# One expert stage, its slot lookup: four products over 128 columns of a one-hot table in place of eight over 64-column halves

## The edit

For each of the four blocks of 128 tokens the lookup is one product over all 128 columns of the one-hot table instead of one product for each half of 64 columns. The same result is written to the same 128 partitions. A call has four products (eight records) in place of eight (sixteen records); there are 99 calls, three before the loops and one in each of the 96 turns.

```diff
     def slots_of(pe, q):
         pe.wait_ge(s["oh"], q + 1)
         pe.wait_ge(s["ix"], q)
         for t in range(4):
-            for c in range(2):
-                mm = pe.matmul(ps[64 * c:64 * c + 64, 6, 0:5], onehot[:, t, 64 * c:64 * c + 64], pick[:, t, :],
-                               start=(t == 0), stop=(t == 3))
+            mm = pe.matmul(ps[:, 6, 0:5], onehot[:, t, :], pick[:, t, :], start=(t == 0), stop=(t == 3))
         mm.then_inc(s["im"], 1)
```

## The program it belongs to

```python
def _swiglu(x, wg, wu, wd):
    return (jax.nn.silu(x @ wg) * (x @ wu)) @ wd

def _moe(h, router_w, router_b, wg, wu, wd, sg, su, sd):
    ...
    order = jnp.argsort(flat_e)
    e_sorted, tok_sorted, gate_sorted = flat_e[order], flat_tok[order], flat_gate[order]
    ...
    tok_buf = jnp.zeros((n_blocks * MOE_BLOCK,), jnp.int32).at[dest].set(tok_sorted).reshape(n_blocks, MOE_BLOCK)
    gate_buf = jnp.zeros((n_blocks * MOE_BLOCK,), jnp.float32).at[dest].set(gate_sorted).reshape(n_blocks, MOE_BLOCK)
    ...
    def step(out, inp):
        tok, gw, e = inp
        y = _swiglu(h[tok], wg[e], wu[e], wd[e]) * gw[:, None].astype(h.dtype)
        return out.at[tok].add(y), None
```

## Baseline

| what | value |
|---|---|
| median of 3 runs | 3502.94 us (3496.05 to 16319.56) |
| profiled execution, its time | 3504.17 us |
| profiled execution, its span | 3502.4 us |
| TensorE granted clock, mean | 0.969 |
| PE busy | 3213.4 us, 92% |
| PEld busy | 2127.4 us, 61% |
| VectorE, ScalarE, GpSimd busy | 42%, 28%, 24% |
| line 3782 on the chain that ended last | 1% of the span |
| experts' weight transfers on that chain | 2% of the span |

### One profiled run, no edit

How to read it: one execution, slowest core, us unless ns; L and a number is a source line. 1 busy time by engine, 2 the same in 40 slices (tenths; PEclk the granted TensorE clock), 3 DMA queues, 4 the chain that set the end, 5 groups by cost and what they waited for, 6 DMA issues and landing times. The chain is left out here.

```text
span 3502.4 us, 65401 instructions
## 1 busy us (share of the span) xinstructions
PE 3213.4 (92%) x26090; PEld 2127.4 (61%) x26090; DVE 1474.5 (42%) x3013; ACT 993.8 (28%) x2009; POOL 839.8 (24%) x765
## 2 busy tenths in 40 slices
PE   7999999999999999999999577769988899999987
PEld 3467555555555687787854366645775465666643
DVE  2325533345222554345357734444455333333324
ACT  3113322221011433222124255444322122222212
POOL 2202322225210024335401000004311233333320
PEclk9999999999999999999999699989999999999999
DMA  5610244212211004532211000001102799999997
GB/s 213 215 53 14 73 165 160 96 60 78 66 45 42 25 25 170 219 128 102 79 62 35 1 4 4 4 33 48 61 29 82 264 363 349 359 362 359 350 392 291
DMA packets 87709, 479.79 MB, mean 137 GB/s; under 512 B 16626, under 2 KB 20594, under 8 KB 41280
## 3 DMA queue, kind: packets, MB, share of 16 engines
q1 hardware_dynamic: 71792, 442.84, 34.1%
q0 software_dynamic: 15696, 33.79, 3.0%
HBM read 463.72 MB, written 29.36 MB: 141 GB/s over the span
## 5 line engine op out<-in xcount | busy, mean ns | idle before, releaser
L1039 PE MATMUL psum<-arena 128*128 128x384 f32 (+1 forms) x2464 | 674.7, 434 | 6.1 <-ACT arena L612 4.9
L1039 PEld LDWEIGHTS psum<-arena 128*128 128x128 f32 x2464 | 463.6, 189 | 221.6 <-issue 22.7
L870 PE MATMUL psum<-arena 128*128 128x256 f32 (+1 forms) x1904 | 512.2, 431 | 21.7 <-PEq L3378 9.2
L870 PEld LDWEIGHTS psum<-arena 128*128 128x128 f32 x1904 | 363.7, 191 | 170.7 <-issue 26.3
L3901 PE MATMUL psum<-arena 128*64 128x256 f32 x3072 | 352.5, 378 | 14.9 <-DMA arena<-exp_w_in 14.2
L3901 PEld LDWEIGHTS psum<-arena 128*64 128x64 f32 x3072 | 232.7, 134 | 159.5 <-issue 53.3
L465 POOL TENSOR_TENSOR arena<-arena 128x512 f32<-128x512 f32 x74 | 98.3, 1329 | 897.6 <-POOLq L2043 266.2
L1167 DVE SCALAR_TENSOR_TENSOR arena<-arena 128x511 f32<-128x511 f32 (+1 forms) x264 | 177.0, 712 | 138.4 <-ACT arena L1145 135.3
L474 POOL TENSOR_TENSOR arena<-arena 128x512 f32<-128x512 f32 (+1 forms) x82 | 125.0, 1525 | 447.0 <-PE psum L1039 245.6
L1117 ACT ACTIVATE arena<-psum 128x384 f32<-128x384 f32 (+1 forms) x176 | 76.4, 436 | 510.4 <-PE psum L1039 510.1
L2749 ACT ACTIVATE arena<-psum 128x256 f32<-128x256 f32 (+2 forms) x456 | 158.3, 359 | 172.2 <-PE psum L2545 106.3
(11 more groups left out here) (489 smaller groups left out, 4941.5 us busy)
## 6 DMA issues: line engine op xcount, KB each, us to landing
arena<-exp_w_in SPq DMA_DIRECT2D x207, 1024.0 KB, 10.7
arena<-w_mod_r_in SPq DMA_DIRECT2D x72, 1024.0 KB, 6.3
arena<-w_ffn_up_in SPq DMA_DIRECT2D x44, 1024.0 KB, 4.8
arena<-w_ffn_down_in SPq DMA_DIRECT2D x32, 704.0 KB, 4.2
arena<-yrows SPq DMA_DIRECT2D x8, 2048.0 KB, 24.3
arena<-w_hgrn_in SPq DMA_DIRECT2D x10, 1024.0 KB, 4.8
arena<-w_even_in_in SPq DMA_DIRECT2D x8, 1024.0 KB, 7.0
arena<-w_in_in SPq DMA_DIRECT2D x15, 512.0 KB, 3.4
```

Of the source, the lines that this page charges most:

```text
L870: mm = pe.matmul(pair_bank(ps, q, x, h), lhsT[:, k, :], rhs[:, k, :], start=(k == 0 and x in (1, 2, 7)), stop=(k == KH - 1), skip_group_ch ...
L1039: return pe.matmul(pair_bank(ps, q, x, h), feed.weights(m, q, x)[:, k, :], b.moving(x)[:, k, :], start=(k == 0 and x in (1, 2, 7)), stop=( ...
```

## Timing with the edit

Run time went up by 1.0%.

The changed kernel takes 3535.16 us (median of 5 runs, 3528.68 to 3542.78) against 3502.94 us before. The ratio is 1.010, with a 95% interval of 1.0085 to 1.0116; it is taken from the fast executions alone, without the one of the kernel before that took 16319.56 us. The medians lie 32 us apart, and the new one lies just above the top of the predicted range (3534 us).

What follows compares the result with a forecast made beforehand. TensorE was taken to set the pace for the first 81 turns and weight transfers for the last 15. 96 turns x 0.31 us = +29.8 us, less 8 us of waits, net +22 us: 3524 us, range 3506 to 3534 us.

Steps and rivals of the forecast that it cites:

- That it would be slower, and why: Lookup on TensorE: 64-column products alternate between array halves, one loading while the other works; 128-column loads lack such a partner; 0.6% slower.
- The cost of a turn: Between hidden transpose and down products: lookup grows from 0.64 us to 0.95 us, 0.31 us more per turn.
- The number of turns and what comes back: Experts' loop: all 96 turns pay 0.31 us, +29.8 us; about half the 14.2 us end wait for weights goes, -8 us.
- That ScalarE's copy hides nothing that matters: Between transpose and down products: ScalarE's copy is already hidden, so the lookup's 0.31 us counts in full while TensorE leads.
- The rival, that eight loads of 128 columns equal sixteen of 64: Lookup: weight load costs by columns alone, so it stays about 0.6 us and the kernel 3502 us; no separate chance given.
- Other engines: Experts' loop: VectorE and the gathers work three turns ahead and don't notice 0.3 us.

## Afterwards

### Why the prediction was right in its mechanism and short in its size

**The main cause.** The kernel became 32 us slower because four products over all 128 columns take longer than eight over halves. Products in different halves of the array run side by side: two half records start 6 or 7 ns apart, and such a pair costs 58 ns, while a record of 128 columns costs 112 ns. The lookup lasted 0.488 us from its first matmul to the first down product, and lasts 0.957 us now. A turn of the first expert loop went from 6.89 to 7.31 us, and the 80 intervals of that loop, each from one transpose of the hidden values to the next, from 552.9 to 586.3 us: +33.5 us in a span that grew by 31.0 us. With the full-width lookup in the first loop alone the kernel lost all of it (ratio 1.0097, 1.0073 to 1.012); with it in the last loop alone the kernel lost nothing that could be measured (0.9999, 0.9987 to 1.001). With no full-width product at all, but the half products made twice over, a turn took 7.35 us, the lookup 0.954 us from its first matmul to the down products, and the kernel 3540.57 us against 3499.34 us (ratio 1.0117, 1.0097 to 1.0137): as much time on TensorE, and about the same loss.

**That it would be slower, and why: right.** The prediction took the price of the new form from another line with the same shapes, eight records of 128 columns in 0.95 us, against 0.64 us for sixteen of 64 columns, and put the cheap form down to the two halves working beside one another. With the same half products made one half after the other, the kernel took 3523.2 us against 3497.6 us and a turn 0.24 us more, so the order over the halves matters by itself. The Trainium skill, "TensorEngine Tiling (Array Packing)", Key Properties, says that different tiles can load weights and multiply in parallel; the trace agrees, with 7 ns between the starts of a pair. The Trainium skill, "TensorE: Matmul & The Clock Gate", LDWEIGHTS (loading the stationary operand), makes a weight load last P / 1.2 ns for P columns, which gives estimates of 107, 53 and 27 ns for 128, 64 and 32 columns; the spacings of 112, 58 and 32 ns measured for them lie 5 ns above that each time.

**The cost of a turn: too small, the step that failed.** The prediction charged 0.31 us, the difference of two busy times: 0.95 us for the line elsewhere, 0.64 us for the lookup. From its start to the start of the down products the lookup costs 0.469 us more, and the rest is two things of 0.08 us each. The group taken as the price was a quick one: its first two records started 27 ns apart, where in the lookup they start 104 ns apart (of that line's nine groups four took 0.95 us, four 1.06 us and the first 1.46 us). And busy time runs from the first start to the last end, while the next group starts before that end: 0.15 us before it behind half records, only 0.07 us behind full-width ones. Of the 0.469 us, 0.060 come back: hidden transpose and lookup now both span the whole array, and the lookup starts 0.198 us after the transpose in place of 0.258. A border between forms moved from ahead of the lookup to behind it. The rest of the turn adds 0.015 us. That makes 0.42 us where 0.31 was charged.

**The number of turns and what comes back: wrong in parts that partly cancel.** The prediction charged all 96 turns, 81 of the first loop and 15 of the last, 29.8 us, and gave back an estimated 8 us of the waits for weights in the last loop. Measured, the last loop gives and takes nothing: its turns last 8.3 us with either form, at the pace of the weight transfers (389 GB/s, DMA engines at 1.02), and TensorE's waits for weights fell from 14.2 to 9.7 us while the lookup filled the time. The right sum is 80 x 0.42 = 34 us, with no term given back; the prediction's was 22. With the predicted 0.31 us the first loop alone would have given 25 us, so it is the cost of a turn that missed, by about 9 us. The range ended at +31 us, and the median lies 1 us above it.

**That ScalarE's copy hides nothing that matters: missed on the other side.** The prediction called the copy hidden and so every change of the lookup worth its full size. With sixteen products over quarters of the array, whose records all start within 0.26 us in place of 0.44, the turn stayed at 6.887 us and the kernel at 3497.7 us against 3497.6. The first weight load of the down products then started 68 ns after the copy's end in the median turn, and 75 ns after it before the change; in nine turns of the kernel before in which the copy ran late, the load came 67 to 69 ns after its end. Copy and lookup ended together. A longer lookup counts in full from there; a shorter one was worth nothing that could be measured.

**The rival, that eight loads of 128 columns equal sixteen of 64: wrong.** It would hold if the records of two halves followed one another, since a record's spacing does go about by its columns, 58 ns for 64 and 112 ns for 128. But two records in different halves share one spacing of 58 ns.

**Other engines.** That VectorE and the gathers, three turns ahead, would not notice was right: in the first loop TensorE stayed 98% busy, and over the whole experts' stage its hidden transpose waited 3.9 us in total for VectorE, before and after.

### What to carry to other kernels

Fewer instructions are not less time: in this kernel's products with five moving columns, TensorE's time goes by the weight columns loaded in each part of the array, and two products that alternate between its halves cost together about half of one that spans both. The order matters too: with all products of one half ahead of the other's, a turn took 0.24 us more. Price such a change by the distance from the first start of one group to the first start of the next, not by busy times, whose tails overlap. And before crediting or charging a link of the chain, look for what ends beside it: here a copy on ScalarE ended at the same moment, so the same step was worth nothing when shortened and counted in full when stretched.

### What the runs showed of the hardware

- Spacing of single-precision records with five moving columns, at a granted clock of 1.00: 112 ns for 128 columns, 58 ns for 64 and 32 ns for 32; records in two halves or four quarters start 6 or 7 ns apart and share that spacing. The first spacing of a group is about 20 ns longer with halves and quarters, and about 8 ns shorter at full width.
- The parts of the array are not in lockstep. With one half's products all ahead of the other's, a down product in the first half started at 3005.96 us, and lookup records that stand ahead of it in the program, in the second half, started at 3006.01 us. The lag of one half, 206 ns, lasted through all 32 records of the gate and up products.
- A change between full-width and half-width products seems to cost 60 to 70 ns: from transpose to lookup 0.258 us with it, 0.198 us without it; and from the lookup's last full-width record to the down products 0.184 us, where its full-width records follow each other after 0.112 us. No run isolated it.
